# Squares of x on two engines, summed on TensorE, and the own-token columns moved into the first chunk

## What was changed

The 512 columns of x are loaded in five pieces without the own tokens, three of them issued by SyncE and two by ScalarE. ScalarE squares the even chunks. VectorE squares the odd ones itself and adds the even square of its pair; TensorE sums each pair over the partitions into one accumulating bank as it comes, and the last two squares apart. The own tokens' columns (all 8 chunks, 64 columns each) are issued behind the first w6 buffer; their squares, sums, power and spread are placed between the matmuls of chunk 0. The roots are spread into bank 5 in place of bank 1.

```diff
 
         with ExitStack() as early:
             xT = sb("xT", [P, KD, XW], F32, early)
-            sq = sb("sq", [P, 2, XW], F32, early)
-            ssum = sb("ssum", [P, XW], F32, early)
+            sq_even = sb("sq_even", [P, 2, SEQ], F32, early)
+            sq_odd = sb("sq_odd", [P, 2, SEQ], F32, early)
             rstd = sb("rstd", [P, XW], F32, early)
             ada_sb = sb("ada_sb", [P, 2 * P], F32, early)
             ada_col = sb("ada_col", [P, 2], F32, early)
...
 
         @block.sync
         def _(sp):
-            for i, (k0, k1) in enumerate(XPARTS):
-                sp.dma_start(xT[:, k0:k1, :], d["xT"][:, k0:k1, :]).then_inc(x_in[i], 16)
+            for i in (0, 2, 4):
+                k0, k1 = XPARTS[i]
+                sp.dma_start(xT[:, k0:k1, 0:SEQ], d["xT"][:, k0:k1, 0:SEQ]).then_inc(x_in[i], 16)
             sp.dma_start(kon[:, :], d["consts"]).then_inc(kon_in, 16)
             for n, u in enumerate(UNITS):
                 if n >= NRAW:
...
                 kind, i = u
                 w = WIDTH[kind]
                 sp.dma_start(raw[:, n % NRAW, 0:w], d[kind][i]).then_inc(raw_landed[n % NRAW], 16)
+                if u == ("w6", 0):
+                    sp.dma_start(xT[:, :, SEQ:XW], d["xT"][:, :, SEQ:XW]).then_inc(xo_in, 16)
                 if u == ("w6", 5):
                     sp.dma_start(cs[:, :, :], d["rope_k"]).then_inc(cs_in, 16)
                     sp.dma_start(csq[:, :, :], d["rope_q"]).then_inc(cs_in, 16)
...
             pool.memset(hid[:, :, :], 0.0).then_inc(fills_done, 1)
             pool.memset(hsum[:, :], 0.0).then_inc(fills_done, 1)
             pool.wait_ge(fills_done, 2)
-            pool.wait_ge(var_done, 3)
-            pool.tensor_tensor(rstd_col[:, :], var[:, :], mhalf[:, :], ALU.pow).then_inc(root_done, 1)
+            pool.wait_ge(var_done, 1)
+            pool.tensor_tensor(rstd_col[:, 0:NT], var[:, 0:NT], mhalf[:, 0:NT], ALU.pow).then_inc(root_done, 1)
 
             def low(n):
                 u = SPLIT[n]
...
                 pool.wait_ge(swapped, 4 * i + 4)
                 pool.tensor_tensor(t_swap[:, i, :], t_swap[:, i, :], cs[:, 1, :], ALU.mult).then_inc(sin_done, 1)
 
-            for n in range(KD + 2):
+            low(0)
+            pool.wait_ge(var_done, 2)
+            pool.tensor_tensor(rstd_col[0:OWN, NT:NT + 1], var[0:OWN, NT:NT + 1], mhalf[0:OWN, NT:NT + 1], ALU.pow)\
+                .then_inc(root_done, 1)
+            for n in range(1, KD + 2):
                 low(n)
             for i in range(3):
                 sine(i)
...
         @block.scalar
         def _(act):
             act.dma_start(vecT[:, :], d["vec_cols"]).then_inc(cols_in, 16)
+            for i in (1, 3):
+                k0, k1 = XPARTS[i]
+                act.dma_start(xT[:, k0:k1, 0:SEQ], d["xT"][:, k0:k1, 0:SEQ]).then_inc(x_in[i], 16)
             act.wait_ge(cols_in, 16)
             act.activation(silc[:, 1, :], vecT[:, V_C:V_C + KD], ACT.Tanh, scale=0.5).then_inc(tanhc_done, 1)
-            for k in range(KD):
-                act.wait_ge(x_in[XPIECE[k]], 16)
-                if k >= 3:
-                    act.wait_ge(sq_added, k - 2)
-                dst = ssum[:, :] if k == 0 else sq[:, k % 2, :]
-                act.activation(dst, xT[:, k, :], ACT.Square).then_inc(sq_done, 1)
+            for j in range(KD // 2):
+                act.wait_ge(x_in[XPIECE[2 * j]], 16)
+                if j >= 2:
+                    act.wait_ge(sq_added, j - 1)
+                act.activation(sq_even[:, j % 2, :], xT[:, 2 * j, 0:SEQ], ACT.Square).then_inc(sq_done, 1)
 
             def high(n):
                 u = SPLIT[n]
...
                 wait_split_slot(act, n)
                 act.activation(w_hi[:, n % NSPLIT, 0:w], raw[:, UNIT[u] % NRAW, 0:w], ACT.Copy).then_inc(hi_done, 1)
 
+            def own_high(c):
+                act.activation(h_own[:, c, :], xT[:, c, SEQ:XW], ACT.Identity, bias=shift[:, c:c + 1])\
+                   .then_inc(own_done, 1)
+
             for c in range(KD):
-                high(c)
+                if c != 1:
+                    high(c)
+                if c == 1:
+                    act.wait_ge(rstd_ready, 2)
+                    act.activation(rstd[:, SEQ:XW], OWN_STAT[:, OWN:2 * OWN], ACT.Copy).then_inc(rstd_done, 1)
                 act.wait_ge(xm_done, c + 1)
                 act.activation(h_hi[:, c, :], xT[:, c, 0:SEQ], ACT.Identity, bias=shift[:, c:c + 1])\
                    .then_inc(h_hi_done, 1)
                 if c == 0:
+                    act.activation(rstd[:, 0:SEQ], RSTD_BANK[:, :], ACT.Copy).then_inc(rstd_done, 1)
+
+                    act.wait_ge(xo_in, 16)
+                    act.wait_ge(sq_added, 3)
+                    act.activation(sq_even[:, 0, :].rearrange("p (k t) -> p k t", k=KD), xT[:, :, SEQ:XW], ACT.Square)\
+                       .then_inc(osq_own, 1)
+                    high(1)
+                elif c == 1:
                     act.wait_ge(xo_done, 1)
-                    act.activation(rstd[:, 0:SEQ], bank[1][:, :], ACT.Copy).then_inc(rstd_done, 1)
-                    act.activation(rstd[:, SEQ:XW], bank[2][:, 0:OWN], ACT.Copy).then_inc(rstd_done, 1)
-                act.activation(h_own[:, c, :], xT[:, c, SEQ:XW], ACT.Identity, bias=shift[:, c:c + 1])\
-                   .then_inc(own_done, 1)
+                    own_high(0)
+                    act.wait_ge(xo_done, 2)
+                    own_high(1)
+                else:
+                    own_high(c)
 
             high(8)
             high(9)
...
             dve.wait_ge(tanhc_done, 1)
             link(dve.scalar_tensor_tensor(silc[:, 0, :], silc[:, 1, :], 1.0, vecT[:, V_C:V_C + KD], ALU.add, ALU.mult))
             dve.tensor_scalar(silc[:, 0, :], silc[:, 0, :], 0.5, None, ALU.mult).then_inc(silc_done, 1)
-            for k in range(1, KD):
-                dve.wait_ge(sq_done, k + 1)
-                if k >= 2:
-                    dve.wait_ge(sq_added, k - 1)
-                dve.tensor_tensor(ssum[:, :], ssum[:, :], sq[:, k % 2, :], ALU.add).then_inc(sq_added, 1)
+            for j in range(KD // 2):
+                o = sq_odd[:, j % 2, :]
+                dve.wait_ge(x_in[XPIECE[2 * j + 1]], 16)
+                if j >= 2:
+                    dve.wait_ge(sq_summed, j - 1)
+                x_odd = xT[:, 2 * j + 1, 0:SEQ]
+                if j == KD // 2 - 1:
+                    dve.tensor_tensor(o, x_odd, x_odd, ALU.mult).then_inc(sq_added, 1)
+                else:
+                    link(dve.tensor_tensor(o, x_odd, x_odd, ALU.mult))
+                    dve.wait_ge(sq_done, j + 1)
+                    dve.tensor_tensor(o, o, sq_even[:, j % 2, :], ALU.add).then_inc(sq_added, 1)
 
             def ada_copy(c):
 
                 dve.wait_ge(ada_ready, c + 1)
                 dve.tensor_copy(ada_sb[:, :], ADA_BANK[:, 0:2 * P]).then_inc(ada_copied, 1)
 
-            dve.memset(var[:, NT:NT + 1], 1.0).then_inc(var_done, 1)
-            dve.wait_ge(var_done, 1)
-            dve.wait_ge(silc_done, 1)
             dve.wait_ge(var_ready, 1)
             dve.tensor_scalar(var[:, 0:NT], bank[0][:, 0:NT], 1.0 / DM, EPS, ALU.mult, ALU.add).then_inc(var_done, 1)
-            dve.tensor_scalar(var[0:OWN, NT:NT + 1], bank[0][0:OWN, NT:NT + 1], 1.0 / DM, EPS, ALU.mult, ALU.add)\
-               .then_inc(var_done, 1)
+            dve.wait_ge(silc_done, 1)
+
+            def own_var():
+                dve.wait_ge(var_ready, 2)
+                dve.tensor_scalar(var[0:OWN, NT:NT + 1], OWN_STAT[0:OWN, 0:1], 1.0 / DM, EPS, ALU.mult, ALU.add)\
+                   .then_inc(var_done, 1)
+
+            def own_modulate(c):
+                dve.wait_ge(rstd_done, 2)
+                dve.scalar_tensor_tensor(xT[:, c, SEQ:XW], xT[:, c, SEQ:XW], amul[:, c:c + 1], rstd[:, SEQ:XW], ALU.mult,
+                                         ALU.mult).then_inc(xo_done, 1)
 
             def modulate(c):
                 dve.wait_ge(col_ready, c + 1)
...
                                        vecT[:, V_GPRE + c:V_GPRE + c + 1], ALU.add, ALU.mult))
                 if c == 0:
                     dve.wait_ge(rstd_ready, 1)
-                    dve.scalar_tensor_tensor(xT[:, 0, 0:SEQ], xT[:, 0, 0:SEQ], amul[:, 0:1], bank[1][:, :], ALU.mult, ALU.mult)\
-                       .then_inc(xm_done, 1)
-                    dve.scalar_tensor_tensor(xT[:, 0, SEQ:XW], xT[:, 0, SEQ:XW], amul[:, 0:1], bank[2][:, 0:OWN], ALU.mult,
-                                             ALU.mult).then_inc(xo_done, 1)
+                    dve.scalar_tensor_tensor(xT[:, 0, 0:SEQ], xT[:, 0, 0:SEQ], amul[:, 0:1], RSTD_BANK[:, :], ALU.mult,
+                                             ALU.mult).then_inc(xm_done, 1)
                     return
-                dve.wait_ge(rstd_done, 2)
-                dve.scalar_tensor_tensor(xT[:, c, :], xT[:, c, :], amul[:, c:c + 1], rstd[:, :], ALU.mult, ALU.mult)\
+                w = SEQ if c == 1 else XW
```

(95 more changed lines are left out.)

## The computation

```python
shift, scale, gate = jnp.split(jax.nn.silu(c) @ w_ada + b_ada, 3, axis=-1)
h = rms_norm(x, g_pre) * (1.0 + scale[:, None, :]) + shift[:, None, :]
proj = h @ w_in                # queries, keys, values, gates of two attention groups
...
y = jnp.concatenate([y_fox, y_nsa], axis=-1) @ w_out
return x + gate[:, None, :] * rms_norm(y, g_post)
```

## Where the time went without the edit

| | us |
|---|---|
| median of 3 runs (187.23 to 197.41) | 188.42 |
| the profiled execution, its time | 188.45 |
| the profiled execution, span of its slowest core | 186.7 |
| TensorE matmul busy | 167.2 (90%) |
| VectorE busy | 91.4 (49%) |
| ScalarE busy | 70.9 (38%) |
| GpSimd busy | 44.7 (24%) |
| DMA, HBM read | 39.35 MB, 212 GB/s over the span |

### Its profile

One profiled execution on the slowest core, in us unless ns is written; L12 is line 12 of the kernel. 1 busy time (PEld: TensorE's weight loads), 2 busy tenths in 40 slices (PEclk: granted clock), 3 DMA queues, 4 the chain that ended last, 5 costly groups with the idle time before them and its releaser, 6 DMA issues.

```text
span 186.7 us, 2950 instructions; the slowest of 8 cores (184.0 to 186.7 us)
## 1 busy us (share of the span) xinstructions
PE 167.2 (90%) x1141; PEld 121.6 (65%) x1141; DVE 91.4 (49%) x179; ACT 70.9 (38%) x143; POOL 44.7 (24%) x39
## 2 busy tenths in 40 slices
PE   5929989999999999689689999999999699989980
PEld 5927755667766875223578988978777567766520
DVE  0182234634345401299981000677859788874303
ACT  2271142412333209951431203634691632444410
POOL 4000630333332207410740502231313330000001
PEclk9995599999999999999999999999999999999997
DMA  4999999999999952999992736603355035950001
GB/s 115 245 285 334 355 329 321 330 346 289 313 321 324 323 211 59 333 291 312 308 387 90 259 126 206 233 14 112 112 210 187 0 112 168 289 223 0 5 0 56
DMA packets 13566, 39.81 MB, mean 213 GB/s; under 512 B 2032, under 2 KB 2416, under 8 KB 13552
## 3 DMA queue, kind: packets, MB, share of 16 engines
q1 hardware_dynamic: 13408, 39.57, 65.1%
q10 hardware_dynamic: 144, 0.05, 0.1%
HBM read 39.35 MB, written 0.26 MB: 212 GB/s over the span
## 4 chain that ended last, share of the span: by engine, by line
PE 33%; DVE 22%; issue 22%; DMA 10%; ACT 9%; POOL 1%; SPq 0%; POOLq 0%; DVEq 0%; ACTq 0%
PE bank L772 8%; PE bank L774 7%; PE bank L773 7%; DMA raw<-in_w2nd 6%; DMA xT<-in_xT 4%; PE bank L799 4%; ACT t_swap L368 4%; DVE B L581 4%; DVE gacc L705 3%; DVE ssum L511 2%; PE bank L898 2%; DVE negm L721 2%; ACT w_hi L349 1%; PE bank L787 1%; ACT prob L464 1%
## 5 line engine op out<-in xcount | busy, mean ns | idle before, releaser
L314 POOL TENSOR_TENSOR w_lo<-raw,w_hi 128x768 fp32r<-128x768 f32 (+2 forms) x24 | 37.2, 1552 | 90.2 <-ACT w_hi L349 90.2
L772 PE MATMUL bank<-h_hi,w_hi 128*128 128x512 f32 x64 | 26.6, 416 | 1.3 <-DVE h_lo L548 1.3
L774 PE MATMUL bank<-h_hi,w_lo 128*128 128x512 f32 x64 | 25.2, 394 | 0.0
L773 PE MATMUL bank<-h_lo,w_hi 128*128 128x512 f32 x64 | 25.1, 391 | 0.0
L349 ACT ACTIVATE w_hi<-raw 128x768 fp32r<-128x768 f32 (+2 forms) x24 | 16.7, 697 | 17.9 <-DMA raw<-in_w2nd 12.1
L772 PE MATMUL bank<-w_hi,h_hi 128*128 128x264 f32 (+1 forms) x64 | 22.9, 358 | 0.0
L774 PE MATMUL bank<-w_hi,h_lo 128*128 128x264 f32 (+1 forms) x64 | 21.6, 337 | 0.0
L773 PE MATMUL bank<-w_lo,h_hi 128*128 128x264 f32 (+1 forms) x64 | 21.6, 337 | 0.0
L354 ACT ACTIVATE h_hi<-xT,shift 128x512 fp32r<-128x512 f32 x8 | 5.8, 722 | 31.9 <-DVE xT L543 27.3
L867 PE MATMUL bank<-raw,h_own 128*64 128x512 f32 x64 | 14.7, 598 | 2.8 <-ACT gates L378 2.5
L816 PE MATMUL bank<-q_bd 128*128 128x128 f32 x68 | 12.0, 349 | 5.4 <-DVE ssum L511 3.3
(11 more groups left out here) (175 smaller groups left out, 252.3 us busy)
## 6 DMA issues: line engine op xcount, KB each, us to landing
raw<-in_ada SPq DMA_DIRECT2D x16, 512.0 KB, 13.0
raw<-in_wq SPq DMA_DIRECT2D x8, 512.0 KB, 12.7
raw<-in_wz SPq DMA_DIRECT2D x8, 512.0 KB, 8.2
raw<-in_gate SPq DMA_DIRECT2D x8, 512.0 KB, 3.7
raw<-in_wo SPq DMA_DIRECT2D x8, 512.0 KB, 8.8
raw<-in_w SPq DMA_DIRECT2D x8, 384.0 KB, 12.2
raw<-in_w2nd SPq DMA_DIRECT2D x8, 260.0 KB, 10.5
raw<-in_fv SPq DMA_DIRECT2D x8, 256.0 KB, 4.5
```

The costliest lines, as they stand in the source:

```text
L314: pool.tensor_tensor(w_lo[:, s, 0:w], raw[:, UNIT[u] % NRAW, 0:w], w_hi[:, s, 0:w].bitcast(F32), ALU.subtract).then_inc(split_done, 1)
L772: pe.matmul(dst, l_hi, r_hi, start=start, stop=False)
L773: pe.matmul(dst, l_hi, r_lo, start=False, stop=False)
L774: return pe.matmul(dst, l_lo, r_hi, start=False, stop=stop)
```

## A guess before measuring

The chain from x to the first product was taken as the bound where the change acts, a full DMA queue behind w6. Gains 0.75 - 0.4 + 0.5, about 0.9 us off 188.42 us, gave 187.5 us, between 184.4 and 189.4 us.

## On the chip

The kernel now needs 0.76% more time.

The change made the kernel slower: 189.79 us median (188.9 to 200.15, 12 runs) against 188.15 us (187.23 to 198.01, 12 runs); the ratio is 1.0076, 95% interval 1.0041 to 1.0112, about 1.4 us.

A forecast was written before the change was run, and what follows sets the result against it.

The forecast's parts named there:

- the term for the loads: Loading of x: two queues gain 0.75 us, the own columns' small pieces cost 0.4 us.
- the earlier first product: Start of chunk 0 on TensorE: first product at about 21.5 us instead of 25.49, 4 us sooner.
- half of 1.5 us: Load of x: 9.0 us at 261 GB/s, 7.5 us at 316; two queues may win about half the difference.
- the small pieces of the own columns: Own columns' load, 0.26 MB in pieces of 256 bytes: 0.8 us wherever placed, perhaps 0.4 us more for their size.
- The sums of squares: Sums over the partitions ahead of chunk 0: end at about 15 us instead of 18.03.
- the weights as the last input: Chunk 0's weights land at 18.44 us; after cutting, w_lo is there at 21.1 us at the earliest.
- These 4 us: Gain at the first product: not expected at the end, since the w2nd transfer behind w6 stands in a full queue.
- Half a microsecond: End of w6: TensorE finishes sooner, so later weights are asked for sooner, perhaps a further half microsecond gained.
- The forecast of a slower end: Own columns' small pieces cost the stream 3 us and more, w2nd lands later: about 192.5 us; over 2% slower: chance 0.06.

## Looking back

### Why the prediction was wrong

Predicted were 187.5 us, 184.4 to 189.4; measured 189.79 us. The main cause of the loss is the new loading of x: with the loads alone put back to one queue of five whole pieces, the kernel took 0.998 of the time before (0.9955 to 1.0007), where the changed kernel takes 1.0076. So the step that missed the time is the term for the loads, which were to win 0.35 us and made the stream of weights later. A second step failed as well, the earlier first product, but that cost little or nothing at the end.

- *The loads: two queues were to win about half of 1.5 us, the small pieces of the own columns to cost 0.4 us.* The sign was wrong, and neither half nor 0.4 came from a row. x came at 260 GB/s with two queues, 261 before: won nothing. The first w2nd buffer (weights used behind w6, on which ScalarE waits) landed 0.8 us later (69.24 against 68.47 us, medians of the eight cores), in another batch of runs 1.5 us (70.27 against 68.80), and 1.6 us with x on one queue but cut to 512 columns with the own columns apart (70.39). In that last kernel TensorE was on time, so it shows the price of the late stream by itself: 1.0043 (1.0012 to 1.0075). TensorE there waited 3.5 to 4.6 us for the gates, to which ScalarE comes only behind the w2nd weights (before, on the same chip, 1.1 to 4.5), and in this wait its granted clock went to 0.50 for 6.8 us on all eight cores (before for 3.4 to 6.8 us on five), so part of the price may be the clock's; no run separates it. The Trainium skill, page "DMA: Bandwidth & Descriptors", section "Issuing engines are not separate DMA queues", says that issuing on several engines "will only save the time on the sequencer it takes to initiate the DMA"; the traces agree, the last piece of x landed at 11.80 us from one queue and at 12.18 us from two on the same chip.
- *The sums of squares were forecast at about 15 us, then the weights as the last input, and the first product of chunk 0 at about 21.5 us, 4 us sooner.* This failed too. The prediction took most of the summing behind the last chunk to be gone; it had moved to TensorE. The squares did come sooner: the last was done at 13.07 us, where the last addition had ended at 14.97. But TensorE sums one pair behind the other, with idle products between, and needed 4.72 us from the last square to the last sum instead of 2.28: VectorE had the sums at 18.05 us instead of 17.27. On core 0 the granted clock went to 0.50 at 14.2 us, and the last two sums took 1.71 and 1.84 us where one had taken 0.95. The weights were not last either: their low part (w_lo) was there at 21.17 us, as forecast (21.1), but the way from the sums to the first product took 6.85 us, as long as before (6.83), so it came at 24.86 us, 0.8 us later than before. Besides, I had taken the profiled core's row (25.49 us) for all cores (median 24.03).
- *Why TensorE was that late.* With x on one queue alone, in another batch, the first product came at 23.05 us where the changed kernel had 26.38: the second queue made TensorE late. The second piece of x then landed at 8.34 us instead of 10.19. The first product also goes with the time at the lower clock: in that batch it came at 22.28 to 23.86 us on the nine cores of the two kernels that were at 0.50 for 6.8 us, at 25.12 to 26.58 us on the four with 10.2 us, and at 26.86 to 27.32 us on the three with 13.7 us. No run holds the clock and moves the pieces alone.
- *These 4 us were not to reach the end, because the w2nd transfer stands in a full queue.* This held, though no 4 us came to test it. On core 7 after, the first product was 1.5 us sooner than on the same core before; the w2nd buffer in its chain was asked for 0.5 us sooner and its transfer took 13.05 us instead of 11.13. The other way round, with two queues and whole rows of x the first buffer was asked for at 62.47 us and landed at 68.79, with one queue on the same chip it was asked for at 59.17 us and landed at 69.19. With the sums put back to the old form, TensorE was at its first product at 22.89 us and the kernel still lost 0.4%.
- *Half a microsecond was to come from TensorE finishing w6 sooner.* It finished 1.85 us later: 0.8 us of it at the first product, and 1.0 us from the own tokens' sums in chunk 0 (1.09 us busy, products of one column). This lateness alone cost nothing that could be measured: with the loads put back w6 ended at 69.74 us and the ratio was 0.998. TensorE has room for it: its wait for the gates, behind the next weights (wq), was 2.6 us before and 1.2 us after (medians). Where w6 ended at 73 us, with two queues and whole rows of x, the loads of wz (weights whose buffers come free as TensorE uses wq) became the last wait on all eight cores and the kernel took 1.0146. In the changed kernel both waits are near each other: on one of eight cores in one execution, four of eight in another, the chain goes through wz. That the lateness adds the remaining 0.3% to the late stream's 0.4% fits these ratios, but their intervals overlap, so it is not shown.
- *The forecast of a slower end* named a stream made late by the own columns, at a cost of 3 us. The late stream came, at 0.8 to 1.6 us, and the detail is probably wrong: with the own columns in 128 rows of 2,048 bytes instead of 1,024 pieces of 256 the buffer still landed 1.2 us late. With x on one queue and all its rows lying together as well it was 0.55 us. Where it is lost can be said for the kernel with x on one queue, cut to 512 columns: at 10 us its DMA had moved 0.06 MB less than the kernel before on the same chip (1.93 against 1.99 MB, medians of the cores), at 30 us 0.50 MB less (8.01 against 8.51), with the DMA engines 0.98 to 1.02 busy from 16 to 28 us in both. At the 320 GB/s or so that this stream moves, 0.50 MB is about 1.6 us by estimate, as much as the buffer was late. What in the new loads does it was not settled.

On the slowest core of the profiled execution a further thing came in. TensorE waited 4.27 us for the gates (2.50 on the slowest core before), and the weights of w2nd were then cut by GpSimd (85.56 to 88.86 us) while VectorE added blocks of keys: two of those four adds took 1.87 and 1.88 us instead of 0.99 to 1.03. The Trainium skill, page "GPSIMD Engine Reference", section "Specifications", says that GpSimd's SBUF interfaces are shared with VectorE and contend with its instructions that have two SBUF inputs; these adds have two, and the trace agrees. The kernel before had such slow adds on three of eight cores, so this is not put down to the change.

### What to carry to other kernels

When the weights come through one queue that is never empty, an earlier first product only lengthens the queue: look which transfer ends the next long wait, and ask what the change does to the stream in front of it, down to how its own input is cut and issued. Work that is taken out of one engine's chain still has to be done by the engine that receives it: ask how long that one needs behind the last input, at the clock it has then. Here a second queue for pieces that are used in order made the second piece land 1.9 us later. Compare all cores before believing a chain: here the slowest core was the only one whose start had become that much faster.

### What was not expected of the hardware

The granted clock of TensorE fell to 0.50 (1.2 GHz, of 2.4) at 12.0 to 14.6 us on all eight cores after the change, and stayed there for 10.2 us on seven of them and 6.8 us on the eighth; before, it was down for 3.4 to 10.2 us on seven cores and not at all on core 3. On core 0 after, TensorE had waited 1.70 us for VectorE until 11.84 us and then worked without a pause at sums of one column and idle products when the clock fell at 14.2 us. It rose again at 24.4 us, while TensorE was at the last idle products ahead of chunk 0, behind the products of the first modulation weights (ada) and the spreading of the roots. The rows of core 0 after, by stretch (us; then busy us of TensorE, its weight loads, VectorE, ScalarE and GpSimd, each with instructions; granted clock, DMA share, GB/s):

```profile
12.00:14.00 2.00, 2.00 (x20) 2.00 (x20) 1.68 (x3) 0.63 (x1) 0.00 (x0) 1.00 1.09 339
14.00:16.00 2.00, 2.00 (x13) 2.00 (x12) 0.00 (x0) 0.00 (x0) 0.00 (x0) 0.56 0.92 288
16.00:20.00 4.00, 4.00 (x28) 2.90 (x27) 0.16 (x1) 0.84 (x1) 1.26 (x2) 0.50 1.00 319
20.00:24.00 4.00, 4.00 (x22) 3.82 (x19) 1.74 (x5) 0.41 (x1) 1.55 (x1) 0.50 1.00 350
```

and of core 3 before:

```profile
16.00:20.00 4.00, 3.32 (x31) 2.75 (x24) 1.93 (x6) 1.15 (x2) 2.82 (x2) 1.00 1.02 353
20.00:24.00 4.00, 2.98 (x26) 1.72 (x26) 0.75 (x1) 2.10 (x5) 1.60 (x1) 1.00 1.02 354
```

On core 0 the clock was at 0.50 while the profile shows TensorE busy for 4.00 us of 4.00; on core 3 it was at 1.00 with 2.98. These rows do not tell what decides it. The other surprise is the issuing: behind a load of 1,024 pieces of 256 bytes SyncE's next two issues took 7.84 us, behind the same bytes in 128 rows 1.35 us (core 4; 7.1 to 7.7 and 1.3 to 1.4 us on three others).
